# Every second wide weight slab requested by ScalarE on its own queue

**Profile.** One profiled execution on the slowest core, in us unless ns is written; L12 is line 12 of the kernel. 1 busy time (PEld: TensorE's weight loads), 2 busy tenths in 40 slices (PEclk: granted clock), 3 DMA queues, 4 the chain that ended last, 5 costly groups with the idle time before them and its releaser, 6 DMA issues.

```text
span 1236.1 us, 15672 instructions; the slowest of 8 cores (1225.4 to 1236.1 us)
## 1 busy us (share of the span) xinstructions
PE 1109.0 (90%) x6574; PEld 873.9 (71%) x6574; DVE 810.3 (66%) x853; ACT 637.5 (52%) x657; POOL 39.1 (3%) x118
## 2 busy tenths in 40 slices
PE   5899999999999999999879899998988987767676
PEld 3688888888888888888657798666666655544444
DVE  4686546365533354424789775988988887777777
ACT  5532232223212332234777775787877776666665
POOL 6000000000000200000000000000000000000000
PEclk9799999999999999899889999989988989999998
DMA  8553233232332235217999995999999999999994
GB/s 259 171 202 112 97 136 107 99 137 73 134 137 94 77 136 171 69 68 220 295 349 329 343 341 195 321 343 342 330 340 337 335 338 341 334 346 341 337 341 174
DMA packets 45240, 285.83 MB, mean 231 GB/s; under 512 B 8929, under 2 KB 8945, under 8 KB 11122
## 3 DMA queue, kind: packets, MB, share of 16 engines
q1 hardware_dynamic: 42496, 282.17, 67.0%
q10 hardware_dynamic: 2674, 2.67, 0.8%
HBM read 284.29 MB, written 0.52 MB: 230 GB/s over the span
## 4 chain that ended last, share of the span: by engine, by line
PE 54%; DMA 20%; DVE 18%; ACT 5%; issue 1%; SPq 1%; DVEq 0%; POOLq 0%; ACTq 0%
DMA ring_raw<-in_w_mlp_down_dram 16%; DVE ring L2009 14%; PE slab_ps L626 10%; PE slab_ps L628 9%; PE slab_ps L627 9%; PE slab_ps L658 6%; DMA ring_raw<-in_w_mlp_up_dram 3%; PE mix_ps L1023 3%; ACT ring_hi L1407 3%; PE slab_ps L1033 2%; PE mix_ps L1020 2%; PE mix_ps L1033 1%; DMA w_raw<-in_w_first_dram 1%; PE mix_ps L1063 1%; PE slab_ps L1023 1%
## 5 line engine op out<-in xcount | busy, mean ns | idle before, releaser
L2009 DVE TENSOR_TENSOR ring<-ring_raw,ring_hi 128x2048 fp32r<-128x2048 f32 x207 | 465.9, 2287 | 77.4 <-ACT ring_hi L1407 76.9
L1407 ACT ACTIVATE ring_hi<-ring_raw 128x2048 fp32r<-128x2048 f32 (+1 forms) x209 | 394.9, 1907 | 102.8 <-DMA ring_raw<-in_w_mlp_down_dram 63.1
L626 PE MATMUL slab_ps<-act,w_hi 128*128 128x512 f32 (+1 forms) x496 | 213.7, 431 | 13.2 <-DVE act L1621 13.2
L628 PE MATMUL slab_ps<-act,w_lo 128*128 128x512 f32 (+1 forms) x496 | 197.1, 397 | 0.0
L627 PE MATMUL slab_ps<-act,w_hi 128*128 128x512 f32 (+1 forms) x496 | 196.7, 397 | 0.0
L1023 PE MATMUL mix_ps<-ring,st 128*128 128x512 f32 x400 | 126.1, 428 | 11.6 <-DVE ring L2009 8.9
L1020 PE MATMUL mix_ps<-ring_hi,st 128*128 128x512 f32 x400 | 121.6, 417 | 9.9 <-ACT ring_hi L1407 5.1
L626 PEld LDWEIGHTS slab_ps<-act,w_hi 128*128 128x128 f32 (+1 forms) x496 | 94.0, 190 | 35.8 <-issue 18.5
L1023 PEld LDWEIGHTS mix_ps<-ring,st 128*128 128x128 f32 x400 | 76.9, 202 | 47.4 <-DVE ring L2009 32.4
L628 PEld LDWEIGHTS slab_ps<-act,w_lo 128*128 128x128 f32 (+1 forms) x496 | 93.8, 189 | 22.9 <-issue 0.8
L627 PEld LDWEIGHTS slab_ps<-act,w_hi 128*128 128x128 f32 (+1 forms) x496 | 94.4, 190 | 16.3 <-issue 1.5
(11 more groups left out here) (397 smaller groups left out, 1308.6 us busy)
## 6 DMA issues: line engine op xcount, KB each, us to landing
ring_raw<-in_w_mlp_up_dram SPq DMA_DIRECT2D x64, 1024.0 KB, 25.6
ring_raw<-in_w_mlp_down_dram SPq DMA_DIRECT2D x64, 1024.0 KB, 33.8
w_raw<-in_w_first_dram SPq DMA_DIRECT2D x30, 1024.0 KB, 4.9
own_raw<-in_w_first_dram SPq DMA_DIRECT2D x26, 1024.0 KB, 5.6
ring_raw<-in_w_mix_out_dram SPq DMA_DIRECT2D x16, 1024.0 KB, 9.9
ring_raw<-in_w_cross_q_dram SPq DMA_DIRECT2D x16, 1024.0 KB, 15.9
ring_raw<-in_w_key_t_dram SPq DMA_DIRECT2D x16, 1024.0 KB, 13.8
ring_raw<-in_w_value_dram SPq DMA_DIRECT2D x16, 1024.0 KB, 11.4
```

The source lines that it names most:

```text
L626: mm(ps, wh, xh, start=first, stop=False)
L628: return mm(ps, wl, xh, start=False, stop=last)
L1407: fn(ring_hi[g % HI][:, lo:up], ring_raw[HOME[g]][:, lo:up], ACT.Copy).then_inc(on["wide_hi"], 1)
L2009: tt(ring[HOME[g]][:], ring_raw[HOME[g]][:], f32(ring_hi[g % HI][:]), ALU.subtract).then_inc(on["wide_lo"], 1)
```

**Timings so far.**

- median of 3 runs: 1240.69 us
- the profiled execution: 1237.82 us (span of the slowest core 1236.1 us)
- TensorE busy: 1109.0 us, 90%
- VectorE busy: 810.3 us, 66%
- ScalarE busy: 637.5 us, 52%
- SyncE's queue: 282.17 MB, 67.0% of 16 engines' time
- ScalarE's queue: 2.67 MB, 0.8%
- chain that ended last: PE 54%, DMA 20%, DVE 18%, ACT 5%

**Computes.**

```python
def reference(x, mem, ...):
    h = rms_norm(x, ln_mix[layer])
    x = x + hybrid_mixer(h, ...)                       # four mixers, then y @ w_mix_out
    h = rms_norm(x, ln_cross[layer])
    m = rms_norm(mem, ln_mem[layer])
    x = x + cross_attention(h, m, w_cross_q, w_cross_kv, w_cross_o)
    h = rms_norm(x, ln_mlp[layer])
    x = x + squared_relu_mlp(h, w_mlp_up, w_mlp_down)  # relu(h @ w_up)**2 @ w_down
    return rms_norm(x, ln_final)
```

**Patch.** From slab 69 on, ScalarE requests the odd slabs, on its own queue. It does so right after it has split the slab ten before, and waits first until the place is free. SyncE requests the others as before, in order. Bytes, places and arithmetic are the same.

```diff
+    AHEAD = 10
+    BY_ACT = [g for g in range(FIRST[VALUE] + RING + 7, FIRST[-1]) if g % 2]
+    STAGE_OF = [(e, i) for e in range(len(SIZE)) for i in range(SIZE[e])]
...
-                    if g < early:
+                    if g < early or g in BY_ACT:
                         continue
...
                     fn(ring_hi[g % HI][:, lo:up], ring_raw[HOME[g]][:, lo:up], ACT.Copy).then_inc(on["wide_hi"], 1)
+                ahead = g + AHEAD
+                if ahead in BY_ACT:
+                    act.wait_ge(on["wide_used"], BEHIND[ahead])
+                    act.dma_start(ring_raw[HOME[ahead]][:], wide_slab(*STAGE_OF[ahead])).then_inc(ring_in[HOME[ahead]], 16)
```

**Predicted.** The prediction took DMA transfers to bound the kernel from 780 us on. 1240.7 us, less 1.5 for spread, plus 4.2 of idle engines and 3 after the last landing gave 1246 us, 8 times in 10 between 1232 and 1256 us.

**After the run.** The edit cost 0.61% of the run time.

The changed kernel takes 1246.26 us in the median (1245.22 us at the least) against 1240.52 us of the kernel before beside it: a ratio of 1.0061, 95% interval 1.0046 to 1.0076. The ratio is taken over the fast runs alone, as the medians take in runs in which the cores of one die had a lower clock and took some per cent longer. The changed kernel is slower, and its time lies in the predicted range. A later repeat, with both kernels on one chip, gave 1.0039 (1.0026 to 1.0052), so some 5 to 8 us are lost.

The account below looks back on a forecast made before the run.

Parts of the forecast that it names:

- The transfers set the pace from 780 us on.: From 780 us on: DMA engines busy near 340 GB/s, a slab landing every 3.09 us, slower than ScalarE's or VectorE's work.
- Late requests leave the engines idle ahead of the saturated stretch, 4.2 us.: Ahead of the saturated stretch: about 1.35 slabs fewer requested over both queues, at 3.09 us each, adding 4.2 us.
- Odd slabs land last, and VectorE splits their neighbours late, 3 us.: At the last landing: VectorE splits waiting slabs in pairs, 1.5 us more per odd slab left, about 2 left, 3 us.
- A request costs ScalarE 0.33 us that its idle time holds.: On ScalarE: issuing a request takes 0.33 us, which fits in its idle time and adds nothing to the sum.
- the rival in which it is held for 2.62 us: Requests hold ScalarE 2.62 us, 6.5 us per pair against 6.2: some 10 us more, 1256 us; no separate chance given.
- The rival that two queues raise the rate.: Last 144 slabs: rate rises from 338 to 347 GB/s, saving 11.6 us, 1229 us; faster by over 0.5% had chance 0.17.
- The sum, 1240.7 - 1.5 + 4.2 + 3, 1246 us.: Whole kernel: 1240.7 us less 1.5 for spread, plus 4.2 idle time and 3 at the last landing: 1246.4, say 1246 us.
- The 1.5 us taken off for the spread between runs: Whole kernel: the profiled execution was quicker than the median, part of that being spread, so 1.5 us was subtracted.
- The idle term: Ahead of the saturated stretch: the 4.2 us of DMA idle time expected from requesting odd slabs later.

**Why the prediction came out within its range.**

**The main cause is the order in which the last slabs land.** The weights come in 1 MB slabs that are split and used in a fixed order. Two queues share the DMA engines: from 1120 to 1180 us the changed kernel's slowest core landed 1231 packets of 8 KB from SyncE's queue and 1221 from ScalarE's. The queue with the odd slabs, asked for later, finishes last: the last odd slab lands 4.3 us after the last even one. Even slabs that have landed wait for the odd one ahead of them, so VectorE has several slabs to split at the end, and on the slowest core of the profiled execution no split of the last five waits for a transfer beyond the first of them. VectorE's last split ends 7.7 and 7.8 us after the last landing (means of the cores in two separate pairs of executions), in the kernel before 4.2 and 4.1 us. From the last landing to the output's landing, the end, it takes a mean of 18.2 us instead of 14.5 and 14.3: 3.7 and 3.9 us more, of 8.0 us between the cores' means in the first pair and 5.4 us in the second. With the last 32 slabs back on one queue the end took 14.3 us; with the odd slabs requested earlier, after the split of the slab twelve before instead of ten, 16.3 us; with one queue but the odd slabs requested late by SyncE, 16.9 us.

The Trainium skill, "DMA: Bandwidth & Descriptors", section "Queues, rings and completion order", says that a DMA engine takes turns between the queues that have work for it; the traces agree, with some 40 packets of each of the two queues landing in every 2 us until the last even slab.

- *The transfers set the pace from 780 us on.* That held: the DMA engines were busy for a share of 0.99 to 1.00 at 333 to 335 GB/s in the slowest core's late stretches.
- *Late requests leave the engines idle ahead of the saturated stretch, 4.2 us.* This step failed. The time in which no DMA engine had a packet, between 690 us and the last landing, was 9.0 us before and 9.5 us after, and 9.1 us in both of the repeat; 14 slabs of the cross-attention's output product landed in 44.8 instead of 44.4 us. The step took every request that comes later as lost transfer time. The odd slabs 69 to 77 were in fact requested 9 to 18 us later, even more than the 2.7 slabs of 3.09 us that the step reckoned with. But SyncE's even slabs were already pending and kept the engines at a share of 0.98 or more from 780 to 800 us; 70 to 78 were requested 1.4 and 0.4 us later than before, no more than the work ahead of them. The gap at 750 to 770 us lies ahead of slab 69, which SyncE requested at 773 us before (mean of the cores), so the change had no request in it to delay. Only when ScalarE asked for every slab from 68 on did the loss come, 48.4 us for those 14 slabs.
- *Odd slabs land last, and VectorE splits their neighbours late, 3 us.* The mechanism was right, the size a little low: 3.7 and 3.9 us.
- *A request costs ScalarE 0.33 us that its idle time holds.* It took 0.334 us; the rival in which it is held for 2.62 us, as SyncE was in the last product of the kernel before (not in the output product, where its requests took 0.328 us in the median), did not come about. Each queue now holds only part of the pending slabs: with the last 32 slabs back on SyncE's queue alone its requests took 2.6 us again.
- *The rival that two queues raise the rate.* They don't: 130 slabs of 1.049 MB in 404.9 and 404.1 us before are 337 GB/s in both, after 335 and 337 GB/s. The Trainium skill, "DMA: Bandwidth & Descriptors", section "Issuing engines are not separate DMA queues", says that requests from several engines run on the same DMA engines and save only issue time; that the rate did not rise agrees.
- *The sum, 1240.7 - 1.5 + 4.2 + 3, 1246 us.* It met the measured 1246.26 us in part by chance. The 1.5 us taken off for the spread between runs did not show: beside the changed kernel the one before took 1240.52 us. The idle term was absent, and in its place the recorded executions carry other differences: 2.5 us in the saturated stretch, of which the repeat shows 0.6 us, and 1.4 us of work ahead of the changed requests, of which it shows 0.7 us.

What stays open: with the last 32 slabs on one queue, and so with the end as short as before, the kernel was still slower, by a ratio of 1.0024 (1.0006 to 1.0041). Some 1 to 5 us are left there that no stretch of the traces places, as the kernel before has no trace from that chip. With one queue and SyncE asking for the odd slabs late, hardly anything is left: that kernel lost 2.7 us (1.5 to 4.0), of which the end is 2.6. So the rest may go with ScalarE's requests or the second queue; with intervals this wide, on two chips, that is not shown. TensorE's mean granted clock in the runs behind these ratios fell by about as much in both, from 0.945 to 0.940 and from 0.967 to 0.962, which speaks against the clock without excluding it.

**What to carry to other kernels.**

Where the DMA engines were saturated, a second queue brought no bytes sooner, 335 and 337 GB/s against 337; it only changed their order. If the consumer takes the pieces in a fixed order, look at which queue will finish last, and put the last pieces on one queue in the order of use. Here that took the end back to 14.3 us, though no variant was faster than the kernel before. Asking late cost nothing while other pending transfers filled the engines, and 4 us for 14 slabs when every request came late.

**What the runs showed of the hardware.**

With one queue, SyncE's requests of the last product took 2.62 us in the median; with the slabs on two queues 0.328 us on SyncE and 0.334 us on ScalarE, at the same DMA share of 0.99 to 1.00 and much the same time to landing (33.8 us before, 34.1 and 31.2 us after). With the last 32 slabs back on SyncE's queue, its requests took 0.33 us up to 1122 us and 2.6 us in the median from 1124 us on (slowest core of the profiled execution). The wait in the requesting instruction goes with the slabs pending on its own queue, not with how busy the engines are.

The granted clock of TensorE fell though the work is the same: from 1120 to 1180 us it was 0.97 to 1.00 of full speed on the eight cores before and 0.91 to 0.97 after. Slabs now become usable in pairs, as an even one waits for the odd one ahead of it, with a longer wait between pairs. With one queue and the odd slabs requested late by SyncE the clock was 0.86 to 0.97 in that stretch, with every slab requested by ScalarE, and so landing in order, 1.00 on all eight cores. In this stretch the fall goes with the order of landing, not with the second queue. In 960 to 1200 us the cores had 0.96 to 0.98 before and 0.93 to 0.96 after, in both pairs of executions. As the transfers set the pace there, the saturated stretch of the repeat was only 0.6 us longer.
